# Rotary pairs of a hybrid attention layer laid 32 rows apart and turned by VectorE

## The diff under test

The columns of the weights of the turned projections (and the gains of group B's queries and keys) are laid out on the host in another order: the first halves of the pairs come to rows 0 to 15 (0 to 7 in the indexer) and the second halves to rows 32 and on, so that the partners stand 32 rows apart. The same order for queries and keys leaves their products as they were. VectorE multiplies rows 32 to 63 by their sine into rows 0 to 31, and rows 0 to 31 into rows 32 to 63 (turn_pairs); the sign is in the table, as the second rows have the negative frequency. The permutation products, their semaphores and the two matrices in the constants are gone. A turn is now four steps instead of three, on 64 of the 128 rows, and it waits for ScalarE's eviction alone. TensorE no longer waits for the turned queries ahead of the first probabilities' transposes but ahead of scores(2), and the first wait for the spread scales stands behind the indexer's keys.

```diff
@@ -56,6 +56,9 @@
 NEG = -1.0e30
 TAKEN = -3.0e38
 ROT, IROT = HD // 4, IDIM // 4
+QUAD = 32
+ROPED = 2 * QUAD
+POS_ROWS = QUAD + ROT // 2
 
 RING = 10
 EARLY = 9
...
@@ -326,7 +329,7 @@
             for kt in range(TT):
                 load(f"xtok{kt}", XTOK[:, kt, :], d["xtok"][:, kt, :])
 
-            late = {("k", 5): (("pos", POSI[0:ROT, :]),),
+            late = {("k", 5): (("pos", POSI[0:POS_ROWS, :]),),
                     ("k", 6): (("adm", ADM[0:Q, :]), ("bias", BIAS[:, :, :])),
...
@@ -623,7 +626,7 @@
 
             dve.wait_ge(loaded["pos"], 16)
             seq(nc.vector.memset(ANG, 0.0))
-            seq(nc.vector.tensor_copy(ANG[0:ROT, :], POSI[0:ROT, :]))
+            seq(nc.vector.tensor_copy(ANG[0:POS_ROWS, :], POSI[0:POS_ROWS, :]))
             for a, b, f in ((TAB_K, TAB_IK, "freq"), (TAB_IK, NTAB, "ifreq")):
                 own[0] += 1
                 nc.vector.tensor_scalar(ANG[:, a:b], ANG[:, a:b], const(f), None, ALU.mult).then_inc(dve_own, 1)
@@ -655,38 +658,44 @@
                     dve.wait_ge(rkb_ready, 1)
                 nc.vector.tensor_copy(RKX[:, grp % 2, :, :], KSCALE[:, grp, :].unsqueeze(2).broadcast_to([P, 8, Q])).then_inc(rkx_ready, 1)
 
+            first, second, both = slice(0, QUAD), slice(QUAD, ROPED), slice(0, ROPED)
+
+            def turn_pairs(tmp, v, sin):
+
+                own[0] += 2
+                nc.vector.tensor_tensor(tmp[first], v[second], sin[second], ALU.mult).then_inc(dve_own, 1)
+                nc.vector.tensor_tensor(tmp[second], v[first], sin[first], ALU.mult).then_inc(dve_own, 1)
+
             def key_rope(h):
-                dve.wait_ge(kperm_mm, h - 7)
                 dve.wait_ge(k_evac, h + 1)
                 tab = slice(TAB_K, TAB_K + T)
-                own[0] += 2
-                nc.vector.tensor_tensor(TMP[:, 0, :], ps[ROTBANK][:, 0:T], SIN[:, tab], ALU.mult).then_inc(dve_own, 1)
-                nc.vector.tensor_tensor(TMP[:, 1, :], KT[:, h, :], COS[:, tab], ALU.mult).then_inc(dve_own, 1)
-                dve.wait_ge(dve_own, own[0])
-                nc.vector.tensor_tensor(KT[:, h, :], TMP[:, 0, :], TMP[:, 1, :], ALU.add).then_inc(k_roped, 1)
+                turn_pairs(TMP[:, 0, :], KT[:, h, :], SIN[:, tab])
+                seq(nc.vector.tensor_tensor(TMP[both, 1, :], KT[both, h, :], COS[both, tab], ALU.mult))
+                nc.vector.tensor_tensor(KT[both, h, :], TMP[both, 0, :], TMP[both, 1, :], ALU.add).then_inc(k_roped, 1)
                 dve.wait_ge(k_roped, h - 7)
 
             lo = slice(0, IDIM)
 
             def own_tab(t):
-                return t[lo, TAB_IQ:TAB_IQ + Q].unsqueeze(1).broadcast_to([IDIM, KC, Q])
+                return t[:, TAB_IQ:TAB_IQ + Q].unsqueeze(1).broadcast_to([P, KC, Q])
 
             def by_q(v):
                 return v.rearrange("p (n q) -> p n q", q=Q)
 
             def indexer_keys_rope():
-                dve.wait_ge(ki_perm, 1)
+                dve.wait_ge(idx_evac, 2)
                 tab = slice(TAB_IK, TAB_IK + T)
-                seq(nc.vector.tensor_tensor(ITMP[lo, 0:T], ps[4][lo, T:2 * T], SIN[lo, tab], ALU.mult))
-                dve.wait_ge(idx_evac, 2)
+                turn_pairs(ITMP[:, 0:T], KISB, SIN[:, tab])
+                dve.wait_ge(dve_own, own[0])
                 seq(nc.vector.tensor_tensor(KIT[lo, :], KISB[lo, :], COS[lo, tab], ALU.mult))
                 nc.vector.tensor_tensor(KIT[lo, :], KIT[lo, :], ITMP[lo, 0:T], ALU.add).then_inc(ki_roped, 1)
                 dve.wait_ge(ki_roped, 1)
 
             def indexer_queries_rope():
-                dve.wait_ge(qi_perm, 1)
-                seq(nc.vector.tensor_tensor(by_q(ITMP[lo, :]), by_q(ps[3][lo, :]), own_tab(SIN), ALU.mult))
-                seq(nc.vector.tensor_tensor(by_q(QIT[lo, :]), by_q(QIT[lo, :]), own_tab(COS), ALU.mult))
+                dve.wait_ge(qir_ready, 1)
+                turn_pairs(by_q(ITMP), by_q(QIT), own_tab(SIN))
+                dve.wait_ge(dve_own, own[0])
+                seq(nc.vector.tensor_tensor(by_q(QIT[lo, :]), by_q(QIT[lo, :]), own_tab(COS)[lo], ALU.mult))
                 nc.vector.tensor_tensor(QIT[lo, :], QIT[lo, :], ITMP[lo, :], ALU.add).then_inc(qi_roped, 1)
 
             def weighted_logits():
@@ -729,14 +738,14 @@
             key_spread(0)
             key_spread(1)
             dve.wait_ge(trig_ready, 2)
-            dve.wait_ge(qperm_mm, 1)
-            dve.wait_ge(q_gained, 2)
             roped = QT[:, :, 2 * Q:4 * Q].rearrange("p i (b q) -> p i b q", q=Q)
             own_cos, own_sin = (t[:, TAB_Q:TAB_Q + Q].unsqueeze(1).unsqueeze(1).broadcast_to([P, 4, 2, Q]) for t in (COS, SIN))
             qtmp = TMP[:, 0, :].rearrange("p (i b q) -> p i b q", i=4, q=Q)
-            seq(nc.vector.tensor_tensor(qtmp, ps[2][:, 0:T].rearrange("p (i b q) -> p i b q", i=4, q=Q), own_sin, ALU.mult))
-            seq(nc.vector.tensor_tensor(roped, roped, own_cos, ALU.mult))
-            nc.vector.tensor_tensor(roped, roped, qtmp, ALU.add).then_inc(q_roped, 1)
+            dve.wait_ge(q_gained, 2)
+            turn_pairs(qtmp, roped, own_sin)
+            dve.wait_ge(dve_own, own[0])
+            seq(nc.vector.tensor_tensor(roped[both], roped[both], own_cos[both], ALU.mult))
+            nc.vector.tensor_tensor(roped[both], roped[both], qtmp[both], ALU.add).then_inc(q_roped, 1)
             dve.wait_ge(q_roped, 1)
 
@@ -958,12 +967,6 @@
                     ins = mm(ps[SSBANK][:, o:o + 1], SQK[:, h % 2, kt * P:(kt + 1) * P], ONES, start=True, stop=True)
                 ins.then_inc(ssk_mm, 1)
 
-            def key_rotated(h):
-                pe.wait_ge(k_evac, h + 1)
-                if h >= 9:
-                    pe.wait_ge(k_roped, h - 8)
-                mm(ps[ROTBANK][:, 0:T], PERM, KT[:, h, :], start=True, stop=True).then_inc(kperm_mm, 1)
-
             def key_scales(m, bank):
 
                 pe.wait_ge(rkx_ready, 2 * m + 2)
@@ -1049,8 +1052,6 @@
                     mm(ps[3][:, 0:T], SUM4[0:Q, :], ADM[0:Q, :], start=True, stop=True).then_inc(adm_mm, 1)
                 if h >= 1:
                     key_sums(h - 1)
-                if h >= 9:
-                    key_rotated(h - 1)
                 if h == 8:
                     pe.wait_ge(qsb_ready, 1)
                     for i in range(4):
@@ -1062,27 +1063,20 @@
                     key_scales(0, 2)
                 if h == 9:
                     pe.wait_ge(q_gained, 2)
-                    pe.wait_ge(rkb_ready, 1)
-                    mm(ps[2][:, 0:T].rearrange("p (i n) -> p i n", i=4), PERM, QT[:, :, 2 * Q:4 * Q], start=True,
-                       stop=True).then_inc(qperm_mm, 1)
                     scores(0)
                     scores(1)
                     for k in IDX_AFTER[h]:
                         indexer(k)
                     indexer_keys()
-                    pe.wait_ge(q_roped, 1)
+                    pe.wait_ge(rkb_ready, 1)
                     probs_transpose(0, 2)
                 if h == 10:
                     pe.wait_ge(idx_evac, 2)
                     for i in range(B4):
                         ins = mm(ps[7][0:IDIM, P * i:P * (i + 1)], QISB[:, IDIM * i:IDIM * (i + 1)], IDENT, start=True, stop=True)
                     ins.then_inc(qi_tr, 1)
-                    mm(ps[4][0:IDIM, T:2 * T], IPERM[0:IDIM, :], KISB[0:IDIM, :], start=True, stop=True).then_inc(ki_perm, 1)
                     pe.wait_ge(sqk_ready, 11)
                     weighted_inputs(0)
-                    pe.wait_ge(qir_ready, 1)
-                    pe.wait_ge(idx_evac, 3)
-                    mm(ps[3][0:IDIM, :], IPERM[0:IDIM, :], QIT[0:IDIM, :], start=True, stop=True).then_inc(qi_perm, 1)
                     pe.wait_ge(y_even, 4)
                     pe.wait_ge(y_odd, 4)
                 if h == 11:
@@ -1111,10 +1105,10 @@
 
             key_sums(15)
             output(1)
-            key_rotated(15)
             output(2)
             output(3)
             key_scales(1, 4)
+            pe.wait_ge(q_roped, 1)
             pe.wait_ge(k_roped, 8)
             scores(2)
             scores(3)
@@ -1200,19 +1194,20 @@
     c[:, CONST_COLS["sum4"]] = p % Q == m % Q
     c[:, CONST_COLS["fold"]] = p % Q == m[:, :Q]
 
-    def rotate(n, rot):
-        half, i, j = rot // 2, np.arange(P)[:, None], np.arange(n)[None, :]
-        return 1.0 * ((i == j - half) & (j < rot) & (j >= half)) - 1.0 * ((i == j + half) & (j < half))
-
-    c[:, CONST_COLS["perm"]] = rotate(P, ROT)
-    c[:, CONST_COLS["iperm"]] = np.tile(rotate(IDIM, IROT)[:IDIM], (P // IDIM, 1))
     for name, rot in (("freq", ROT), ("ifreq", IROT)):
         half = rot // 2
         f = np.float32(1.0) / np.power(np.float32(THETA), np.arange(half, dtype=np.float32) / np.float32(half))
-        c[:rot, CONST_COLS[name]] = np.concatenate([f, f])[:, None]
+        c[:half, CONST_COLS[name]] = f[:, None]
+        c[QUAD:QUAD + half, CONST_COLS[name]] = -f[:, None]
     c[:, CONST_COLS["rank"]] = np.arange(PK)[None, :]
     c[:, CONST_COLS["mhalf"]] = -0.5
     return c
+
+
```

(23 more changed lines are left out.)

## The computation

```python
def partial_rope(x, pos):
    rot = x.shape[-1] // ROPE_FRACTION
    half = rot // 2
    ...
    x1 = x[..., :half].astype(jnp.float32)
    x2 = x[..., half:rot].astype(jnp.float32)
    r1 = (x1 * cos - x2 * sin).astype(x.dtype)
    r2 = (x2 * cos + x1 * sin).astype(x.dtype)
    return jnp.concatenate([r1, r2, x[..., rot:]], axis=-1)
...
        qa = rms_norm(qa.reshape(B, S, N_HEADS_A, HEAD_DIM), qk_norm_a[i, 0])
        ka = rms_norm(ka.reshape(B, S, N_HEADS_A, HEAD_DIM), qk_norm_a[i, 1])
        va = va.reshape(B, S, N_HEADS_A, HEAD_DIM)
        out_a = chunked_relpos_attention(qa, ka, va, rel_bias[i])
        qb = partial_rope(rms_norm(qb.reshape(B, S, N_HEADS_B, HEAD_DIM), qk_norm_b[i, 0]), positions)
        kb = partial_rope(rms_norm(kb.reshape(B, S, N_HEADS_B, HEAD_DIM), qk_norm_b[i, 1]), positions)
        vb = vb.reshape(B, S, N_HEADS_B, HEAD_DIM)
        qi = partial_rope(qi.reshape(B, S, IDX_HEADS, IDX_DIM), positions)
        ki = partial_rope(ki[:, :, None, :], positions)[:, :, 0, :]
        out_b = dsa_attention(qb, kb, vb, qi, ki, wi)
        h = h + jnp.concatenate([out_a, out_b], axis=-1) @ w_out[i]
        h = h + peer_ffn(rms_norm(h, norm_ffn[i]), peer_query[i], peer_sub_keys[i], peer_u[i], peer_v[i])
```

## The kernel as it stood

| | before |
|---|---|
| median of 3 runs | 568.35 us (565.87 to 568.85) |
| the profiled execution: time, span of its slowest core | 564.43 us, 562.8 us |
| spans of the cores | 556.4 to 562.8 us |
| PE, PEld busy | 338.1 us (60%), 201.3 us (36%) |
| DVE, ACT, POOL busy | 173.4 us (31%), 86.4 us (15%), 207.9 us (37%) |
| DMA | 182.82 MB, mean 325 GB/s |
| chain that ended last | DMA 49%, PE 29%, DVE 7%, issue 5%, POOL 5%, ACT 2% |
| GpSimd's low part, L393, 128x512 | x68, 1310 ns each |

### Its profile

The page is one execution under the profiler, slowest core; times in us unless marked ns, Lnnn a source line. Parts: engine busy times, 40 slices in busy tenths (PEclk is TensorE's granted clock), DMA queues, the critical chain, the costliest instruction groups (busy, mean ns, idle before and its releaser), DMA issues.

```text
span 562.8 us, 7205 instructions; the slowest of 8 cores (556.4 to 562.8 us)
## 1 busy us (share of the span) xinstructions
PE 338.1 (60%) x2642; PEld 201.3 (36%) x2642; DVE 173.4 (31%) x296; ACT 86.4 (15%) x186; POOL 207.9 (37%) x149
## 2 busy tenths in 40 slices
PE   2799998869999998985556000000000665666594
PEld 2777767649889874841002000000000000000120
DVE  0900511140322742101000787777675000000101
ACT  2623234223323322100011000000001000000001
POOL 0874656506214640000000168989474332310000
PEclk9899999998999998997675555555555655555586
DMA  7999999999979979999999999999999999999994
GB/s 228 349 332 345 340 337 308 329 333 342 342 242 323 342 251 295 342 342 344 342 350 318 336 346 342 346 335 331 323 345 334 345 341 348 317 340 338 338 339 172
DMA packets 27348, 182.82 MB, mean 325 GB/s; under 512 B 3313, under 2 KB 3857, under 8 KB 6321
## 3 DMA queue, kind: packets, MB, share of 16 engines
q1 hardware_dynamic: 17810, 114.97, 60.7%
q0 software_dynamic: 9216, 67.11, 35.1%
q10 hardware_dynamic: 288, 0.27, 0.2%
HBM read 182.09 MB, written 0.26 MB: 324 GB/s over the span
## 4 chain that ended last, share of the span: by engine, by line
DMA 49%; PE 29%; DVE 7%; issue 5%; POOL 5%; ACT 2%; SPq 1%; DVEq 0%; POOLq 0%; ACTq 0%
DMA later<-in_v,expert_index 15%; DMA later<-in_u,expert_index 10%; DMA ring<-in_w_query 9%; DMA ring<-in_w_k 8%; PE bank L1005 5%; DMA later<-in_w_proj 5%; PE bank L948 3%; PE bank L944 3%; PE bank L885 3%; PE bank L945 3%; PE bank L1029 3%; POOL later L370 2%; DMA ring<-in_w_ki 1%; POOL stage L370 1%; DVE later L847 1%
## 5 line engine op out<-in xcount | busy, mean ns | idle before, releaser
L1176 PE MATMUL bank<-later,work 128*32 128x512 f32 x160 | 37.3, 1027 | 148.6 <-DVE work L852 127.2
L393 POOL TENSOR_TENSOR w_lo<-ring,w_hi 128x512 fp32r<-128x512 f32 (+1 forms) x68 | 87.7, 1310 | 80.3 <-ACT w_hi L427 79.1
L885 PE MATMUL bank<-ring,own_t 128*32 128x512 f32 x448 | 64.8, 697 | 19.2 <-DMA ring<-in_w_query 15.3
L944 PE MATMUL bank<-x_hi,w_hi 128*128 128x256 f32 x256 | 66.3, 291 | 8.4 <-ACT w_hi L427 8.4
L1176 PEld LDWEIGHTS bank<-later,work 128*32 128x32 f32 x160 | 4.8, 140 | 179.7 <-issue 179.7
L370 POOL DMA_INDIRECT later<-in_u,expert_index x20 | 40.2, 2012 | 76.1 <-DVE expert_index L836 64.0
L945 PE MATMUL bank<-x_lo,w_hi 128*128 128x256 f32 x256 | 64.8, 285 | 0.0
L944 PEld LDWEIGHTS bank<-x_hi,w_hi 128*128 128x128 f32 x256 | 49.4, 193 | 11.2 <-issue 11.0
L427 ACT ACTIVATE w_hi<-ring 128x512 fp32r<-128x512 f32 (+1 forms) x68 | 38.5, 611 | 90.3 <-DMA ring<-in_w_k 59.8
L847 DVE SCALAR_TENSOR_TENSOR later<-later,work 128x2048 f32<-128x2048 f32 x20 | 45.8, 2292 | 14.4 <-DMA later<-in_u,expert_index 14.2
L945 PEld LDWEIGHTS bank<-x_lo,w_hi 128*128 128x128 f32 x256 | 49.5, 193 | 0.1
(11 more groups left out here) (205 smaller groups left out, 346.0 us busy)
## 6 DMA issues: line engine op xcount, KB each, us to landing
ring<-in_w_k SPq DMA_DIRECT2D x16, 1024.0 KB, 22.8
ring<-in_w_q SPq DMA_DIRECT2D x16, 1024.0 KB, 24.2
ring<-in_w_query SPq DMA_DIRECT2D x16, 1024.0 KB, 26.9
ring<-in_w_out SPq DMA_DIRECT2D x15, 1024.0 KB, 19.0
ring<-in_w_v SPq DMA_DIRECT2D x10, 1024.0 KB, 21.8
ring<-in_w_gate SPq DMA_DIRECT2D x9, 1024.0 KB, 28.7
ring<-in_w_idx SPq DMA_DIRECT2D x16, 520.0 KB, 16.9
later<-in_w_v SPq DMA_DIRECT2D x5, 1024.0 KB, 13.8
```

The lines of the kernel that those rows point to most:

```text
L393: nc.gpsimd.tensor_tensor(WL[:, u, 0:n], w, WH[:, u, 0:n].bitcast(F32), ALU.subtract).then_inc(lo_ready, 1)
L885: ins = mm(blocks(bank, b), lhsT, w[:, BW * b:BW * (b + 1)], start=first, stop=last)
L944: mm(dst, WH[:, u, c], XH[:, k, :], start=k == 0, stop=False)
L1176: ins = mm(blocks(PEERBANK, b), DG[:, g, :], PICKED[pick_slot(n)][:, BW * b:BW * (b + 1)], start=g == 0, stop=g == PICKS - 1)
```

## Measured

The edit hardly moved the run time (-0.46%).

| | before | changed |
|---|---|---|
| median of 20 runs, side by side on the same chips | 567.85 us (565.16 to 570.47) | 565.04 us (563.62 to 567.85) |
| ratio to the kernel before, 95% interval | | 0.9954 (0.9943 to 0.9966) |
| the profiled execution: time, span of its slowest core | 564.43 us, 562.8 us | 563.62 us, 562.1 us |

The change saves 0.46%, about 2.6 us; 565.0 us had been forecast. On another chip the same two kernels later differed by less (ratio 0.9988, see the experiments).

A forecast was written before the change was run, and what follows sets the result against it. TensorE sets the pace from about 126 us to the end of the key heads, then the DMA; 568.35 - 3.3 (last head earlier) - 0.3 (smaller constants) = 564.7, taken as 565.0 us, range 562.5 to 568.5.

The forecast's parts named there:

- The time of a key's product: Four key permutations between the two DMA gaps, taken at 0.54 us each, were to save 2.2 us of TensorE's time.
- The two products ahead of the first gap: Permutations of key 9 (0.54 us) and the indexer keys (0.57), before the DMA gap at 160 us: together 1.1 us saved.
- The sum of the terms: Last key head about 3.3 us earlier, smaller constants 0.3 us, taken off 568.35 us: 564.7, forecast as 565.0.
- The queries' product: The queries' permutation of 1.00 us gains nothing, as VectorE's last eviction must end before the value products anyway.
- The tail: The stretch after 206 us, about 1 us shorter, lies under transfers already issued.
- The strongest rival: In the key heads VectorE and GpSimd slow each other, gaps grow by 3 us or so: 571.5 us; slower had 0.09.
- The smaller constants: Constants without the permutation matrices save 0.1 MB of transfers, 0.3 us at 340 GB/s.

## Review

### Why the prediction was right, and where its terms were not

**The main cause.** The kernel became 2.6 us faster (ratio 0.9954, 0.9943 to 0.9966; 565.04 us) because TensorE, which sets the pace from 126 us to the end of the products of the 16 key heads, lost its products with the permutation matrices: a key head fell from 6.62 to 6.20 us at full clock. With as many needless products put back at the old places, and VectorE still turning the pairs, a head took 6.62 us again and the kernel 1.0027 times the time before. With five needless products more in each of five heads, 10.75 us by the stream's own pace, the ratio was 1.0163, some 10 to 12 us more than the changed kernel. Nothing covers TensorE's time there, since every slot of the ring is taken and the DMA stands still until TensorE frees one. Take TensorE's stretch between the sums of squares that follow key 9 and those of key 15 (key sums 9 and 15), at full clock and without idle time that no wait explains: it fell from 65.2 us to 62.6, which is put together from 26.55 us up to key sums 10, in a kernel with 24 tiny products ahead that only shift its later instructions, and 36.03 behind them.

**The time of a key's product.** The prediction took 0.54 us for each, from the chain of waits, and 2.2 us for the four between the two gaps of the DMA (the stretches at about 160 and 205 us in which it moves little). The distance from head to head fell by 0.43 us only, and the five products added in a row took 2.15 us, 0.43 each. The chain gives the first matmul behind another kind of work more than it takes in the stream. From the sums of key 10 to those of key 15 the saving is 1.8 to 1.9 us at full clock, not 2.2.

**The two products ahead of the first gap.** The prediction gave 1.1 us for the permutations of key 9 and of the indexer's keys. This is the step that failed. Where no instructions come late, the stretch from key sums 9 to 10 fell from 27.37 to 26.55 us, 0.82: the weighted inputs must also wait for ScalarE's eviction of key 10, which now ends last (their products, 14.07 us, begin 0.24 us behind it). And as the change left it, the stretch did not fall at all on most cores but took 27.3 to 29.2 us in the first trace of the changed kernel and 27.5 to 32.9 in the second: TensorE ran dry of instructions in the middle of the value products, for 0.6 us on average over the cores in the first and 2.0 us in the second. With 24 tiny products ahead, which only shift where the pieces of the program end, this idle time was gone and the kernel took 561.56 us instead of 563.67. The traces of the kernel before have such an idle time too, but behind the second value products (0.3 to 1.0 us on five of eight cores in the first, 0.2 to 0.4 on four in the other). So the change moved the boundary to a worse place. The sum of the terms was 3.6 us and 2.6 were measured. Of the 1.0 us between them the traces have 0.9: 0.2 is the idle time (0.6 us on average against 0.4 before), 0.3 the wait for ScalarE and 0.4 the keys' products. The traces are single executions, so this is an estimate.

**The queries' product.** That its 1.00 us was worth nothing held: from the end of the weighted inputs to the value products it was 1.24 us before (158.55 to 159.79) and 1.23 after (158.33 to 159.56), as VectorE's last eviction sets it.

**The tail.** That the stretch behind the last key head is covered held. The change shortened it by 0.95 us (7.75 to 6.80 us until the load that waits for the scores), and with 4.0 us more in it the kernel took 563.54 us against 563.67 beside it.

**The strongest rival.** VectorE and GpSimd were to slow each other until GpSimd sets the pace. VectorE's steps do take up to 1.41 us instead of 0.42 where they meet GpSimd's subtraction, but they did so in the kernel before too (up to 1.33 us), the subtraction took 1.329 us a part in the first trace of the changed kernel and 1.312 in the other, against 1.310, and a head kept 6.20 us on every core at full clock. The steps across the rows cost the same as those on the same rows, 0.41 against 0.42 us. The Trainium skill, in "Vector Engine (DVE) Microarchitecture Reference", section 3.8, has moves between the groups of 32 rows as free for an instruction of up to 32 partitions; the trace agrees.

**How much of the number is luck.** 565.0 us had been forecast and 565.04 were measured. The forecast took its sum off a median of three runs, 568.35 us, where twenty gave 567.85, and the terms for TensorE's products were 0.7 us too large; the two errors largely cancel. The mechanism and the direction held, but the hit to a tenth did not come from the terms.

**What stays open.** On another chip the ratio was 0.9988 (0.9972 to 1.0005), 1.9 us less of a gain than the first. The late instructions were more than three times as long there (2.0 against 0.6 us), which by itself would make 1.4 of the 1.9 us; that it does was only worked out, not tried, and on the first chip four cores of the changed kernel ran at a lower clock (0.71 to 0.72 in all its runs), of which it is not on record whether the kernel before did so beside it. The smaller constants (0.3 us in the sum) were not measured by themselves; the profiles have 182.82 MB before and 182.76 after, 0.06 MB less, which at 340 GB/s would be 0.2 us. The kernel with the products put back is 1.5 us above the kernel before, and 1.0 us of it stands in the stretch from key sums 9 to 10 (28.4 us on average at full clock against 27.37), with late instructions on four cores. Why a piece of the program comes late at one boundary and in time at another was not followed up.

### What to carry to other kernels

Find the moments at which a transfer that stands still goes on, and count an engine's time only up to them: the same product was worth 0.43 us in a key head, nothing ahead of a later wait, and nothing behind the last head. Take an instruction's price from the distance between repeats of its surroundings, not from the chain, whose first entries are long. And where a change adds or removes instructions, look in the trace for idle time with no releaser in a fast run of short instructions: a piece of the program may now arrive late there, and a few needless instructions at a covered place can be worth more than the change.

### What the runs showed of the hardware

TensorE's program comes in pieces: the profile lists 22 transfers of instructions on one queue, 0.36 MB, so 16 KB each, one for about 240 of TensorE's 5240 matmuls and weight loads. A run of 128 matmuls of 32 columns' weights passes in 3.5 to 3.7 us, and in the two traces of the changed kernel TensorE stood still in the middle of it on 13 of 16 cores, always behind its 1149th matmul, for 0.2 to 4.5 us, until 2.2 to 2.7 us (once 3.2) after the start of the next such transfer. The Trainium skill, in "Runtime: NRT & Kernel Launch", section "Instruction fetch mechanics", has the program streamed in blocks of 16 KiB, 256 instructions, with the cost of a boundary mostly hidden. The size agrees with the 16 KB of the profile's rows; that it is hidden does not hold here, where up to 4.48 us were lost at one boundary, with the DMA at a share of 0.95 meanwhile.

After the longest of these (4.48 us of idle time) TensorE's granted clock was 0.50 from 163.1 to 166.5 us, the lower of its two levels (1.2 GHz), and then full again. It fell likewise on core 7 of the same trace after 2.29 us of idle time, and not on its cores 5 and 6 after 2.29 and 2.71. The next key head's matmuls stood 0.21 us apart meanwhile, instead of 0.12:

```profile
164.89 0.21 PE bank L953
165.10 0.21 PE bank L954
165.31 0.21 PE bank L953
...
166.85 0.12 PE bank L953
166.97 0.12 PE bank L954
```
